# Where the sample's attention groups stand among the prompt's jobs in a hybrid decoder step

**Trace summary.** How to read it: one execution, slowest core, us unless ns; L and a number is a source line. 1 busy time by engine, 2 the same in 40 slices (tenths; PEclk the granted TensorE clock), 3 DMA queues, 4 the chain that set the end, 5 groups by cost and what they waited for, 6 DMA issues and landing times. The chain is left out here.

```text
span 1823.5 us, 19165 instructions
## 1 busy us (share of the span) xinstructions
PE 1390.4 (76%) x7353; PEld 798.5 (44%) x7353; DVE 707.2 (39%) x1346; ACT 444.7 (24%) x925; POOL 616.9 (34%) x657
## 2 busy tenths in 40 slices
PE   5799997768755584948888879929978677699950
PEld 5535554634422242424443437718854333344420
DVE  3259999624574625362000121153231111112218
ACT  2521153222226722324223320111111010011110
POOL 2100789967422132323444420000043232334420
PEclk9899997879867587978998997957989898899985
DMA  6502121124422133424544543081128987878803
GB/s 225 180 24 73 47 70 58 44 66 119 123 81 87 47 105 93 140 84 122 162 142 125 169 139 125 14 332 45 48 90 334 373 329 309 328 296 319 320 15 142
DMA packets 91480, 270.90 MB, mean 149 GB/s; under 512 B 18159, under 2 KB 54759, under 8 KB 80823
## 3 DMA queue, kind: packets, MB, share of 16 engines
q1 hardware_dynamic: 52944, 159.35, 23.6%
q0 software_dynamic: 35968, 107.07, 18.7%
q10 hardware_dynamic: 2479, 3.27, 0.5%
HBM read 294.68 MB, written 23.00 MB: 174 GB/s over the span
## 5 line engine op out<-in xcount | busy, mean ns | idle before, releaser
L964 PE MATMUL ps<-arena 128*128 128x64 f32 (+3 forms) x1216 | 353.4, 457 | 30.4 <-ACT arena L1477 16.0
L964 PEld LDWEIGHTS ps<-arena 128*128 128x128 f32 (+1 forms) x1216 | 198.1, 208 | 183.4 <-issue 157.4
L1277 PE MATMUL ps<-arena 128*64 128x256 f32 x1568 | 207.9, 412 | 62.0 <-DMA arena<-in_w_gu,arena 60.2
L880 POOL DMA_INDIRECT arena<-in_cache_v,arena x128 | 126.7, 990 | 215.7 <-PE ps L1031 181.2
L872 POOL DMA_INDIRECT arena<-in_cache_k,arena x128 | 123.2, 963 | 179.5 <-PE ps L993 142.9
L1277 PEld LDWEIGHTS ps<-arena 128*64 128x64 f32 x1568 | 115.5, 147 | 149.9 <-DMA arena<-in_w_gu,arena 71.1
L970 PE MATMUL ps<-arena 128*128 128x256 f32 (+5 forms) x640 | 138.2, 383 | 10.0 <-ACT arena L1477 9.3
L1343 ACT ACTIVATE arena<-ps 128x256 f32<-128x256 f32 (+5 forms) x148 | 60.9, 420 | 335.2 <-PE ps L1137 78.5
L926 POOL DMA_INDIRECT scr_ypair<-arena x49 | 50.5, 1031 | 259.8 <-ACT arena L1597 257.0
L970 PEld LDWEIGHTS ps<-arena 128*128 128x128 f32 (+1 forms) x640 | 114.6, 206 | 33.6 <-ACT arena L1477 9.7
L848 POOL TENSOR_TENSOR arena<-arena 128x816 f32<-128x816 f32 x58 | 103.0, 1775 | 26.9 <-DVE arena L1701 11.2
(11 more groups left out here) (307 smaller groups left out, 1812.7 us busy)
## 6 DMA issues: line engine op xcount, KB each, us to landing
arena<-in_w_gu SPq DMA_DIRECT2D x32, 2048.0 KB
arena<-in_w_dn SPq DMA_DIRECT2D x32, 1024.0 KB
arena<-in_w_in SPq DMA_DIRECT2D x20, 1024.0 KB
arena<-in_w_attn_out SPq DMA_DIRECT2D x8, 512.0 KB
arena<-in_w_o SPq DMA_DIRECT2D x4, 1024.0 KB
arena<-in_w_pg SPq DMA_DIRECT2D x4, 1024.0 KB
arena<-scr_ypair SPq DMA_DIRECT2D x4, 1024.0 KB, 6.4
arena<-in_x_prompt SPq DMA_DIRECT2D x4, 512.0 KB, 12.1
```

Source lines behind the costliest of these rows:

```text
L880: pl.indirect_dma_start(vunit[:, 2 * j + t, :], None, I["cache_v"], bass.IndirectOffsetOnAxis(ap=offs[:, t, n:n + 1], axis=0)).then_inc(v_ ...
L964: mm = nc.tensor.matmul(out, w[:, k], hT[:, k, a:b], start=(k == 0), stop=(k == KC - 1))
L1277: mm = nc.tensor.matmul(PS[2 + p % 2][64 * half:64 * half + 64, 0:2 * P], xT[:, p % 3, j, 64 * h:64 * h + 64], w[:, k, half, :], start=(k ...
```

**Starting point.**

| what | value |
|---|---|
| median of 3 runs | 1820.54 us (1811.85 to 1822.28) |
| profiled execution, own time | 1825.33 us |
| span in the profile | 1823.5 us |
| mean granted TensorE clock | 0.858 |
| TensorE matmul busy | 1390.4 us (76%) |
| VectorE busy | 707.2 us (39%) |
| ScalarE busy | 444.7 us (24%) |
| GpSimd busy | 616.9 us (34%) |
| key gathers L872, value gathers L880 | 128 and 128, 123.2 and 126.7 us of GpSimd |

**Reference program.**

```python
def token_mixing(h, conv_prefix, attend_fn, ...):
    a_glu, b_glu, q, k, v, qi, ki, wi, g_c, g_a = jnp.split(h @ w_in, IN_SPLITS, axis=-1)
    glu = a_glu * jax.nn.sigmoid(b_glu)
    buf = jnp.concatenate([conv_prefix, glu], axis=1)
    c = jax.nn.silu(layer_norm(causal_depthwise_conv(buf, conv_w, conv_b), lnc_g, lnc_b))
    conv_branch = c @ w_conv_out
    o = attend_fn(q, k, v, qi, ki, wi)      # prompt: top 128 of 512 keys; sample: top 256 of 4104
    attn_branch = o.reshape(B, T, ATT_W) @ w_attn_out
    gc = jax.nn.sigmoid(g_c + b_gate[:D_MODEL])
    ga = jax.nn.sigmoid(g_a + b_gate[D_MODEL:])
    return (gc * conv_branch + ga * attn_branch) @ w_o, ...
...
# then LN1, a hierarchical mixture of 32 experts (2 of them per token), a gated term, LN2
```

**Change tried.** The conv branch's projection no longer stands between the attention units, and the prompt's list is cut in two behind the last unit. The first part is taken whole ahead of the sample's first group; the 16 groups are spread over the second part (`cbP`, `cbS`, `gaP`, `gaS`, `abP`). The first stretch of cost 8 goes. VectorE's list, the order of the weight loads and the bank numbers are derived from the new order.

```diff
@@ -162,14 +162,13 @@
         jobs += [("pv", u - 3)] if u >= 3 else []
         if norm:
             jobs += norm.pop(0)
-        elif conv:
-            jobs += [conv.pop(0)]
-    assert not conv
+    first = len(jobs)
+    jobs += conv
     for g in range(4):
         for c in range(2):
             jobs += [("gaP", g, c), ("gaS", g, c)]
     jobs += [("abP", g, c) for g in range(4) for c in range(2)]
-    return jobs
+    return jobs[:first], jobs[first:]
@@ -184,12 +183,8 @@
 def interleaved():
 
-    rest, pieces = prompt_jobs(), sample_jobs()
+    (jobs, rest), pieces = prompt_jobs(), sample_jobs()
     per = sum(cost(j) for j in rest) / len(pieces)
-    jobs, credit = [], 8.0
-    while rest and credit > 0:
-        credit -= cost(rest[0])
-        jobs.append(rest.pop(0))
     credit = 0.0
     for piece in pieces:
         jobs.append(piece)
```

**Forecast.** TensorE, with gaps, was taken to bound the mixing stage: units to near 650 us, then 16 groups of 29 us (464 us), ending near 1115 to 1120 instead of 1090, 30 us slower. Forecast 1850 us, range 1800 to 1885.

**After the run.** Slower: a run takes 4.3% more time than it did.

| | before | after |
|---|---|---|
| median | 1820.22 us (10 runs, 1811.85 to 1823.07) | 1895.1 us (9 runs, 1892.64 to 1903.44) |
| ratio | | 1.0426 (95% interval 1.0407 to 1.0446) |
| span in the profile | 1823.5 us | 1901.7 us |
| mean granted TensorE clock | 0.858 | 0.836 |
| TensorE, VectorE, ScalarE, GpSimd busy | 1390.4, 707.2, 444.7, 616.9 us | 1420.7, 707.3, 455.6, 612.9 us |

The change costs 75 us. The work is the same, and so is the busy time of VectorE. The mixing stage ends where the transpose of the sample's output (`oT`) starts: at 1163.5 us, against 1088.3 us before. That is 75.2 of the 78.2 us between the two profiled spans, so the stages behind it move nearly as a block.

The account below looks back on a forecast made before the run.

Parts of the forecast that it names:

- TensorE bounds the stage and takes its jobs in order: Mixing stage, 430 to 1090 us: TensorE bounds it with gaps, idle 130 us before 850 us and 40 after.
- the stages behind move as a block: Behind the mixing stage: the later stages should shift together with its end, forecast near 1115 to 1120 us instead of 1090.
- the first part ends near 650 us: Units alone: they follow VectorE, 165 plus 20 us of work at 80 to 90 per cent density, about 220 us.
- a group takes 29 us in the second part: 16 sample groups behind the units: 23 to 24 us busy and 5 to 6 idle each, 464 us in all.
- the waits within the groups don't shrink: Within a sample group: TensorE's waits for the exponential and the turned weights stay, with less to stand in between.
- the 58.5 us of waits for VectorE's weights stay: First part: TensorE's 58.5 us of waits stay, as the top-k rounds stand in one block before and after.
- groups freed of VectorE's rounds might cycle at 25 us: Second part, faster case: with the first part ending at 640, the stage ends at 1040; about 1775 us; faster by over 1%: 0.17.

**Why the forecast had the side right and the size wrong.**

The forecast was 1850 us, 30 slower, with a range to 1885; it measured 1895, 75 slower. The main cause of the 75 us is that the cut parts two streams that covered each other's waits: TensorE, which takes its jobs in order, is idle 222 us of the mixing stage instead of 177 and busy 522 instead of 492. Shown by four changes. With the list cut alone, the conv projection left between the units, the kernel took 1906.8 us. With the conv projection moved alone, without the cut, it took 1819.8 us against 1820.5. With six of the 16 sample groups put back among the units it took 1821.6 us: they lengthen the units' part by 83 us and shorten the part behind it by 157. And with all gathers but the first group's left out of both kernels, a gap of 60 us remains between them.

The 45 us of idle time lie in the groups: the waits between their own steps, which the units' jobs had covered in part, grew from 65 to 110 us, while all other waits add up to 112 us before and after. The 30 us of busy time go with the units and the indexer for the most part (the matmuls of the groups grew by 16 us, those of the filler, the prompt's jobs that stand among the groups, fell by 13): alone, waiting for VectorE and ScalarE, TensorE does their matmuls in 127 us instead of 103, at a granted clock of 0.55 from 497 to 686 us. As far as a run shows, these slower matmuls only fill time in which it would wait: with matmuls that nobody needs added in the waits of the units' part, and a higher clock, they took 112 us, and the units ended at the same time.

- That TensorE bounds the stage and takes its jobs in order, so that a wait is covered only by jobs that stand in it: right in the order and the covering, and the cause as measured. While the units run alone, though, TensorE does not set the pace: its waits there fell from 112 to 26 us with the added matmuls, and the units still ended at 686 us.
- That the stages behind move as a block: right but for 3 us; the mixing stage ends 75.2 us later, and the profiled span is 78.2 us longer.
- That the first part ends near 650 us: this step failed. It ends at 686. The forecast took VectorE's work from 430 us on, 185 us, at 80 to 90 per cent density. The work was right, the density was not: it measured 190 us in 256, 74 per cent, as VectorE isn't the only one that sets the pace. Beside its idle time the trace shows ScalarE busy 31 of 33 us around the first units (497 to 530 us), with 1.283 us for each table load, and TensorE itself, at a granted clock of 0.50, busy for all of 607 to 627 us. How the 36 us divide between these stays open, as no run changed ScalarE's share. The two parts of the forecast, to 650 us and 464 us behind it, add up to 1114 us and measured 1164; 36 of these 50 us are here.
- That a group takes 29 us in the second part, 23 to 24 busy and 5 to 6 idle: nearly right. It takes 29.9 us, 23.0 busy and 6.9 idle, 478 us instead of 464, the other 14 us.
- That the waits within the groups don't shrink: they grew, from 65 to 110 us.
- That the 58.5 us of waits for VectorE's weights stay: 62.4 us. It was read rightly that the rounds were never covered.
- That groups freed of VectorE's rounds might cycle at 25 us, which would have made the kernel faster: they didn't. With the conv projection left among the units, the groups had less between them and still took 29 us each, with more waits.

The granted clock of the units' part looks like a cause and is hardly one. It falls to 0.50, the lower level of 1.2 GHz, for 530 to 650 us, in which TensorE is busy 60 of 120 us, and is 0.86 in the part behind it, where it is busy 368 of 478 us. The Trainium skill (TensorE: Matmul & The Clock Gate, "What's actually happening") states that the slow clock is the default and that activity lifts it. The trace agrees in 420 to 460 us, 1.00 with 37 of 40 busy, and doesn't in 607 to 627 us, where TensorE is busy throughout by the profile and the clock stays at 0.50; the measurement decides. That the low clock costs little was tried: with matmuls added in the waits, and the clock at 0.77 instead of 0.55 over the units, the units ended at the same 686 us and the kernel gained 5 us. One stretch of 25 us stayed at 0.50 in that run, so what the clock costs there isn't shown. Nor was the clock of the groups' part tried: 0.86, against 0.92 for the ten groups of the run with six put back.

**What to carry to other kernels.**

When two streams on an in-order engine each wait for other engines, price a schedule that parts them by the idle time each shows on its own, not by the large waits that the merged trace shows: the ones that matter are those that the merging had hidden. Not all of one stream has to stand in the other: with six groups of sixteen among the units, and so more filler for each of the ten behind them, the time was back to within 0.2%. Before filler is moved into a wait, look at what that lets start together: here filler put where the groups wait for the softmax ran two rounds of gathers into one, and the kernel took 67 us more.

**What the runs showed of the hardware that was not expected.**

The gathers delay engines that don't wait for them, and cost some 100 us in either kernel. No wait of TensorE is ended by a gather while the 16 groups run behind the cut; yet with 240 of the 256 left out, the changed kernel falls from 1895 to 1779 us and the kernel before from 1820 to 1718. TensorE's idle time for which the profile shows no releaser, 32 us in the groups' part of the changed kernel and 130 us in the run where the gathers go out 16 in a row, is nil in the changed kernel without them. VectorE's maximum over a group's logits shows the same. Its idle time by releaser, in the changed kernel (L1005 are the logits' matmuls; "remote" is a release that the profile puts down to no instruction):

```profile
  remote: 165.1, 12
  PE ps L1005: 69.1, 4
```

and with the first group's gathers alone:

```profile
  PE ps L1005: 153.5, 16
```

With all gathers it starts 2.2 to 5.2 us after the last matmul that it waits for in 12 of 16 groups; with the gathers of one group alone 0.06 to 0.07 us after it in all 16. The profile models the ends of matmuls, so it doesn't tell which of the two engines was late. By which way the gathers act was not tried, and issue and traffic were left out together. The Trainium skill (SBUF — State Buffer, "Who interferes with whom") states that a DMA never contends with a compute engine, as it has ports of its own there. These runs neither confirm nor deny that for the memory's ports. Read as a rule for a kernel's time it doesn't hold here, with 116 and 102 us gained without the gathers, and the measurement decides.
